# The last piece's expert groups fetch u and v as one row per slot

### Which function is being tuned?

```python
# t: 544 tokens x 1024; 8 heads, 16 experts per head and token, 16384 experts
q = (tb @ w_q); s = scores of q against 128 keys in each of two halves
sv, si = top_k(s, 16); fv, fi = top_k(all 256 sums of both halves, 16)
idx = the 16 experts (row numbers); g = softmax(fv)
act = gelu(einsum('thkd,td->thk', u_emb[idx], tb))
out = einsum('thk,thkd->td', g * act, v_emb[idx])
```

### Which lines change?

In groups 9 to 16 (the last piece, `WIDE` = 9) the u row and the v row of an expert come as one row of 8 KB from a new input `uv`, which holds both tables side by side. One gather per slot replaces the gather per slot and the gather per token. The rows land in a ring of 13 buffers of 1 MB, built from memory that the dense part no longer needs and from the old rings. The dot reads the left half. The right half stays in the buffer until the products: every four slots VectorE and ScalarE compute the gelu of these four columns, VectorE spreads the four columns of weights over `sel` (128x128), and TensorE takes the four right halves as moving data. The products sum over slots instead of over tokens, and the PSUM banks are 0 and 1, or 2 and 3, in turn. `h_stored` and `x_free` are new semaphores; `rows_by_token` is no longer called for these groups. Totals and flushes come one group earlier.

```diff
+WIDE = FIRST[-1]
+XRING = 13
...
+        xring = [WR[:, 0:INNER], WR[:, INNER:2 * INNER], HNR[:, 0:INNER], SCR[:, 0:INNER], SCR[:, 6656:6656 + INNER], hT,
+                 XR[:, KT * NMAX:KT * NMAX + INNER]] + [EXR[:, i * INNER:(i + 1) * INNER] for i in range(6)]
+        sw = sb("sw", [P, 2, 4 * GT])[:]
...
-                    sp.dma_start(a["prompt_h"], hT).then_inc(stored, 16)
+                    sp.dma_start(a["prompt_h"], hT).then_inc(h_stored, 16)
...
+            def wide_values(i, quad):
+
+                q, bank = (i - WIDE) * (SLOTS // 4) + quad, 2 * ((i - WIDE) % 2)
+                if q == 0:
+                    pe.wait_ge(sc_ready, 4 * len(PIECES))
+                    pe.wait_ge(q_ready, HS * len(PIECES))
+                if quad == 0 and i >= WIDE + 2:
+                    pe.wait_ge(evac_done, i - 1)
+                pe.wait_ge(sw_ready, q + 1)
+                for h in range(2):
+                    for c in range(4):
+                        v = xring[(4 * q + c) % XRING][:, D_MODEL + 512 * h:D_MODEL + 512 * (h + 1)]
+                        last = pe.matmul(ps[GT * c:GT * (c + 1), bank + h, :], sw[:, q % 2, GT * c:GT * (c + 1)], v,
+                                         start=quad == 0, stop=quad == SLOTS // 4 - 1)
+                last.then_inc(x_free, 1)
...
-                if s == 0 and 2 <= i <= NGR + 1:
+                if s == 0 and 2 <= i <= WIDE:
                     values(i - 2, 7)
-                if s and s % 4 == 0 and 1 <= i <= NGR:
+                if s and s % 4 == 0 and 1 <= i < WIDE:
                     values(i - 1, s // 4 - 1)
-                if s in (6, 10) and 2 <= i <= NGR + 1:
+                if i == WIDE and 3 <= s <= 10:
+                    values(i - 1, s - 3)
+                if s == 2 and WIDE < i <= NGR:
+                    wide_values(i - 1, SLOTS // 4 - 1)
+                if s >= 6 and s % 4 == 2 and WIDE <= i < NGR:
+                    wide_values(i, (s - 6) // 4)
+                if s in (6, 10) and 2 <= i <= WIDE + 1:
                     total(i - 2, (s - 6) // 4)
+                if s in (18, 22) and WIDE < i <= NGR:
+                    total(i - 1, (s - 18) // 4)
...
+                if i < WIDE:
+                    bank = V_BANK
+                    act.wait_ge(v_free, (i + 1) * (GT // 4))
+                else:
+                    bank = 2 * ((i - WIDE) % 2)
+                    act.wait_ge(x_free, (i - WIDE + 1) * (SLOTS // 4))
                 act.wait_ge(fin_mm, 2 * i)
-                act.activation(evac, ps[:, V_BANK:V_BANK + 2, :], ACT.Copy).then_inc(evac_done, 1)
+                act.activation(evac, ps[:, bank:bank + 2, :], ACT.Copy).then_inc(evac_done, 1)
+
+            def quad_tanh(i, quad):
+
+                cols = slice(4 * quad, 4 * quad + 4)
+                act.wait_ge(quad_in, (i - WIDE) * (SLOTS // 4) + quad + 1)
+                act.activation(gth[:, cols], g3[:, cols], ACT.Tanh, scale=GELU_S).then_inc(quad_th, 1)
...
-                if s == 1 and 2 <= i <= NGR + 1:
+                if s == 1 and 2 <= i <= WIDE + 1:
                     empty(i - 2)
+                if s == 17 and WIDE < i <= NGR:
+                    empty(i - 1)
                 if s == (28 if i in EDGE else 4) and i + 1 < NGR:
                     load_tokens(i + 1)
                 if i + 1 < NGR:
                     for j in range(2):
                         if s == (EDGE_SLOT + 4 + 8 * j if i in EDGE else 6 + 11 * j):
                             softmax_exp(2 * (i + 1) + j)
-                if s == 14 and i >= 2 and i - 2 in LAST_OF:
+                if s == 14 and 2 <= i <= WIDE + 1 and i - 2 in LAST_OF:
                     token_norm(LAST_OF[i - 2])
-                if s == 20 and i >= 2 and i - 2 in LAST_OF:
+                if s == 20 and 2 <= i <= WIDE + 1 and i - 2 in LAST_OF:
                     store(LAST_OF[i - 2])
-                if s == SLOTS - 1 and i < NGR:
+                if s == 26 and i > WIDE and i - 1 in LAST_OF:
+                    token_norm(LAST_OF[i - 1])
+                if s == 30 and i > WIDE and i - 1 in LAST_OF:
+                    store(LAST_OF[i - 1])
+                if s % 4 == 3 and WIDE <= i < NGR:
+                    quad_tanh(i, s // 4)
+                if s == SLOTS - 1 and i < WIDE:
...
+            def gather_x(i, s):
+
+                m = (i - WIDE) * SLOTS + s
+                if m == 0:
+                    pool.wait_ge(sc_mm, 4 * len(PIECES))
+                if s % TOPK == 0:
+                    pool.wait_ge(idx_ready, 2 * i + s // TOPK + 1)
+                if m == 5:
+                    pool.wait_ge(h_stored, 16)
+                if m == 7:
+                    pool.wait_ge(u_free, WIDE * SLOTS)
+                if m == 9:
+                    pool.wait_ge(v_free, WIDE * (GT // 4))
+                if m >= XRING:
+                    pool.wait_ge(x_free, (m - XRING) // 4 + 1)
+                pool.nop(nofuse=True)
+                pool.indirect_dma_start(xring[m % XRING], None, a["uv"],
+                                        bass.IndirectOffsetOnAxis(ap=gidx[:, i % 2, s:s + 1], axis=0)
+                                        ).then_inc(x_in[m % XRING], 16)
+
             for s in range(SLOTS):
                 gather_u(0, s)
-            for i in range(NGR):
+            for i in range(WIDE):
                 for t in range(GT):
                     gather_v(i, t)
-                    if i + 1 < NGR:
+                    if i + 1 < WIDE:
                         gather_u(i + 1, t)
+                    elif t % 4 == 3:
+                        gather_x(WIDE, t // 4)
+            for i in range(WIDE, NGR):
+                for s in range(GT // 4 if i == WIDE else 0, SLOTS):
+                    gather_x(i, s)
...
+                n, m = i * SLOTS + s, (i - WIDE) * SLOTS + s
+                if i < WIDE:
+                    dve.wait_ge(u_in[n % URING], (n // URING + 1) * 16)
+                    u = uring[n % URING]
+                else:
+                    dve.wait_ge(x_in[m % XRING], (m // XRING + 1) * 16)
+                    u = xring[m % XRING][:, 0:D_MODEL]
...
+            def quad_input(i, quad):
+
+                cols = slice(4 * quad, 4 * quad + 4)
+                z = act_z[:, i % 2, cols]
+                dve.wait_ge(u_free, i * SLOTS + 4 * quad + 4)
+                ch.link(dve.tensor_tensor(g1[:, cols], z, z, ALU.mult))
+                ch.link(dve.tensor_scalar(g1[:, cols], g1[:, cols], GELU_C, 1.0, ALU.mult, ALU.add))
+                dve.tensor_tensor(g3[:, cols], g1[:, cols], z, ALU.mult).then_inc(quad_in, 1)
+
+            def quad_weights(i, quad):
+
+                q, cols = (i - WIDE) * (SLOTS // 4) + quad, slice(4 * quad, 4 * quad + 4)
+                dve.wait_ge(quad_th, q + 1)
+                ch.link(dve.scalar_tensor_tensor(out=g1[:, cols], in0=gth[:, cols], scalar=1.0, in1=act_z[:, i % 2, cols],
+                                                 op0=ALU.add, op1=ALU.mult))
+                ch.link(dve.tensor_tensor(g1[:, cols], g1[:, cols], gw[:, i % 2, cols], ALU.mult))
+                if q >= 2:
+                    dve.wait_ge(x_free, q - 1)
+                dve.tensor_tensor(sw[:, q % 2, :].rearrange("p (c t) -> p c t", t=GT), bc1(cc("sel"), 4), bc(g1[:, cols], GT),
+                                  ALU.mult).then_inc(sw_ready, 1)
...
-                if s == 2 and 1 <= i <= NGR:
+                if s == 2 and 1 <= i <= WIDE:
...
-                    if s == first + step + 3 * gap + 1:
+                    if s == first + step + 3 * gap + 1 and i + 1 < WIDE:
                         rows_by_token(i + 1)
-                if s in (8, 12) and 2 <= i <= NGR + 1:
+                if s in (8, 12) and 2 <= i <= WIDE + 1:
                     flush(i - 2, (s - 8) // 4)
-                if s == 18 and i >= 2 and i - 2 in LAST_OF:
+                if s in (20, 24) and WIDE < i <= NGR:
+                    flush(i - 1, (s - 20) // 4)
+                if s == 18 and 2 <= i <= WIDE + 1 and i - 2 in LAST_OF:
                     final_norm(LAST_OF[i - 2])
+                if s == 28 and i > WIDE and i - 1 in LAST_OF:
+                    final_norm(LAST_OF[i - 1])
+                if s == 1 and WIDE < i <= NGR:
+                    quad_weights(i - 1, SLOTS // 4 - 1)
+                if s >= 5 and s % 4 == 1 and WIDE <= i < NGR:
+                    quad_weights(i, (s - 5) // 4)
                 if i < NGR:
                     if s == 0:
                         dve.wait_ge(tb_full[i % 2], 64 * (i // 2 + 1))
                     dot(i, s)
-                    if s == SLOTS - 1:
+                    if i >= WIDE and s % 4 == 3:
+                        quad_input(i, s // 4)
+                    elif s == SLOTS - 1:
                         gelu_input(i)
...
-        "u": g["peer_u"][0], "v": g["peer_v"][0],
+        "u": g["peer_u"][0], "v": g["peer_v"][0], "uv": np.concatenate([g["peer_u"][0], g["peer_v"][0]], 1),
```

(18 more changed lines are left out.)

### What did one profiled run look like?

How to read it: one execution, slowest core, us unless ns; L and a number is a source line. 1 busy time by engine, 2 the same in 40 slices (tenths; PEclk the granted TensorE clock), 3 DMA queues, 4 the chain that set the end, 5 groups by cost and what they waited for, 6 DMA issues and landing times.

```text
span 2501.4 us, 30796 instructions
## 1 busy us (share of the span) xinstructions
PE 1687.8 (67%) x10383; PEld 1166.6 (47%) x10383; DVE 1545.4 (62%) x3892; ACT 477.4 (19%) x1388; POOL 1209.9 (48%) x1096
## 2 busy tenths in 40 slices
PE   7899966676997998767998999923323333333334
PEld 7799865412886776645776676700000000000000
DVE  5634188877477538887667856367657657567440
ACT  3344233100243123321233401200000000000000
POOL 0000001154334534434445555587777787777773
PEclk9999988656999999888999999955666555565656
DMA  6387755299999998957999999999999999999996
GB/s 232 130 272 257 237 167 190 93 334 343 395 360 358 409 367 320 343 185 249 396 351 358 355 397 399 384 337 369 374 364 360 375 339 373 374 379 349 376 366 225
DMA packets 218028, 803.00 MB, mean 321 GB/s; under 512 B 25328, under 2 KB 25584, under 8 KB 214672
## 3 DMA queue, kind: packets, MB, share of 16 engines
q0 software_dynamic: 156672, 570.49, 61.4%
q1 hardware_dynamic: 57312, 219.39, 24.1%
q10 hardware_dynamic: 3888, 11.15, 1.6%
HBM read 779.88 MB, written 12.14 MB: 317 GB/s over the span
## 4 chain that ended last, share of the span: by engine, by line
PE 17%; DMA 13%; issue 9%; DVE 9%; POOL 8%; ACT 1%; POOLq 0%; DVEq 0%; SPq 0%
PE ps L446 8%; DMA s_exr<-in_v,s_gidxT 7%; DMA s_exr<-in_u,s_gidx 6%; PE ps L729 5%; POOL s_exr L1166 4%; POOL s_exr L1178 4%; DVE s_exr L1512 4%; PE ps L429 1%; PE ps L554 1%; PE ps L501 0%; DMA s_scr<-in_x 0%; DVE s_tk_eq L1490 0%; PE ps L739 0%; DVE s_tk_eq L1486 0%; DVE s_tk_sel L1492 0%
## 5 line engine op out<-in xcount | busy, mean ns | idle before, releaser
L1166 POOL DMA_INDIRECT s_exr<-in_u,s_gidx x544 | 584.7, 1075 | 985.5 <-DVE s_act_z L1512 470.0
L1512 DVE CUSTOM_DVE_ANT_0 s_exr<-s_exr,s_tbg 128x1024 f32<-128x1024 f32 x544 | 659.5, 1222 | 398.0 <-DMA s_exr<-in_u,s_gidx 395.1
L729 PE MATMUL ps<-s_exr,s_zb 128*32 128x512 f32 x2176 | 396.9, 863 | 546.9 <-DMA s_exr<-in_v,s_gidxT 546.9
L1178 POOL DMA_INDIRECT s_exr<-in_v,s_gidxT x544 | 621.2, 1142 | 282.1 <-issue 164.9
L446 PE MATMUL ps<-s_hnr,s_wr 128*128 128x128 f32 (+2 forms) x4224 | 711.3, 327 | 62.8 <-ACT s_hist_p L866 37.6
L446 PEld LDWEIGHTS ps<-s_hnr,s_wr 128*128 128x128 f32 x4224 | 641.1, 197 | 143.3 <-issue 87.2
L729 PEld LDWEIGHTS ps<-s_exr,s_zb 128*32 128x32 f32 x2176 | 79.5, 138 | 823.5 <-issue 822.7
L1223 DVE SCALAR_TENSOR_TENSOR s_scr<-s_scr,s_par 128x128 f32<-128x128 f32 (+2 forms) x288 | 122.9, 427 | 10.2
L429 PE MATMUL ps<-s_xr,s_wr 128*128 128x128 f32 (+2 forms) x768 | 127.0, 323 | 1.4 <-DMA s_wr<-in_wstream 1.3
L429 PEld LDWEIGHTS ps<-s_xr,s_wr 128*128 128x128 f32 x768 | 113.8, 192 | 21.0 <-issue 10.2
L995 ACT ACTIVATE s_tk_e<-s_tk_fv,s_tk_nm 128x16 f32<-128x16 f32 x34 | 10.5, 308 | 488.3 <-DVE s_tk_nm L1479 488.3
(11 more groups left out here) (260 smaller groups left out, 1856.9 us busy)
## 6 DMA issues: line engine op xcount, KB each, us to landing
s_wr<-in_wstream SPq DMA_DIRECT2D x360, 512.0 KB, 6.6
s_exr<-in_u,s_gidx POOLq DMA_INDIRECT x544, 6.6
s_exr<-in_v,s_gidxT POOLq DMA_INDIRECT x544, 7.0
s_tbg<-s_h2e ACTq DMA_DIRECT2D x36, 128.0 KB, 7.1
s_xr<-in_sample_h_in SPq DMA_DIRECT2D x4, 1024.0 KB, 8.5
s_scr<-in_sample_h_in SPq DMA_DIRECT2D x4, 1024.0 KB, 5.4
out_sample_h_out<-s_xr SPq DMA_DIRECT2D x4, 1024.0 KB, 6.5
out_sample_h_out<-s_scr SPq DMA_DIRECT2D x4, 1024.0 KB, 8.3
```

Source lines behind the costliest of these rows:

```text
L729: last = pe.matmul(ps[GT * c:GT * (c + 1), V_BANK + h, :], ZB[:, i % 2, 31 * t + 31:31 * t + 63], vring[(i * GT + t) % VRING][:, 512 * h:5 ...
L1166: pool.indirect_dma_start(uring[n % URING], None, a["u"], bass.IndirectOffsetOnAxis(ap=gidx[:, i % 2, s:s + 1], axis=0)).then_inc(u_in[n % ...
L1178: pool.indirect_dma_start(vring[n % VRING], None, a["v"], bass.IndirectOffsetOnAxis(ap=gidxT[:, i % 3, t:t + 1], axis=0)).then_inc(v_in[n ...
L1512: dve.tensor_tensor_reduce(out=u, in0=u, in1=tbg[:, i % 2, :], scale=1.0, scalar=0.0, op0=ALU.mult, op1=ALU.add, accum_out=act_z[:, i % 2, ...
```

### What were the times without the change?

| | |
|---|---|
| runs, median of 3 | 2502.25 us (2496.41 to 2505.7) |
| profiled execution, its own time | 2503.26 us |
| its span | 2501.4 us |
| TensorE, VectorE, ScalarE, GpSimd busy | 1687.8, 1545.4, 477.4, 1209.9 us |
| DMA moved over the span | 803.00 MB, mean 321 GB/s |

### Did it help?

Run time went down by 2.3%.

| | before | after |
|---|---|---|
| median of 8 runs | 2505.84 us (2496.41 to 2509.31) | 2446.83 us (2441.42 to 2450.67) |
| profiled execution, its span | 2503.26, 2501.4 us | 2443.64, 2441.8 us |

The ratio is 0.9769, with a 95% interval of 0.9754 to 0.9785: 2.3% faster, where 3.0% was forecast. The prediction said 2427 us and 2396 to 2488, so the time lies in the range, 20 us above the number.

A forecast was written before the change was run, and what follows sets the result against it. The prediction took transfers, slowed by a short queue, as the bound. Change-over until 1766, 247 rows x 2.59 (640) and 19.6 at the end gave a span of 2425.6 us, say 2427 us measured; range 2396 to 2488.

The forecast's parts named there:

- What bounds it: Last expert groups, 1700 to 2400 us: transfers set the pace, at 367 GB/s because a short queue doesn't hide latency.
- The rate: Groups 9 to 16: transfers at 405 GB/s, the mean of three backlogged stretches, so 2.59 us per slot of u and v.
- The change-over: From group 8's v gathers to wide rows: the tenth row flows from about 1766 us, bounds -21 or +19.
- The first pause: Group 8's v ring of eight fills until its weights exist: next v gather at 1706 us, engines stand some 10 us.
- 5 us for the quad held behind the first wide product: While group 8's remaining v rows are fetched: 5 us added for four v rows whose products wait behind group 9's first.
- 2 for x9: Ahead of the tenth 8 KB row: 2 us, since its gather waits for all of group 8's v.
- The ends: Behind the last landing, now that u and v end together: dot, input, tanh and weights added, 19.6 us instead of 16.6.
- Would the ring hold?: Thirteen buffers freed by fours: release takes 8.5 us, 12 with routing; nine buffers beyond, 23 us of transfers, cover it.
- VectorE: Groups 9 to 16: 2.23 us of work per slot, hidden under transfers of 2.59 with 0.36 to spare; busy near 85%.
- rival 3: Groups 9 to 16: VectorE becomes the bound, stalled by the round trip over ScalarE; 3.1 us per slot, 2553 us; chance 0.06.
- rival 1: Groups 9 to 16: the gathers' rate stays at 360 to 367 GB/s whatever the queue; 2490 to 2512 us; chance 0.12.
- Rival 2: Groups 9 to 16: half the gain, 2.72 to 2.83 us per slot, 2458 to 2486 us; chance 0.10.

The follow-up runs named there:

- half dots: The kernel before, with the dots of groups 9 to 16 over half the columns, the other half of each sum left out: 2445.61 us, ratio 0.9786.
- the slow issue: The kernel after, with a GpSimd memset and a wait for it ahead of each 8 KB-row gather from the tenth on: 2602.25 us, ratio 1.0415.

### Why the prediction held, and where it was off

**What bounds it: the right numbers, the wrong reading.** "Supply and drain are nearly equal, so no backlog forms" holds. But the prediction put the shortest gather, 1.24 us, against 1.28 us of transfer, and blamed the missing 12% on latency that a short queue doesn't hide. With half dots a gather of u lands only 7.9 us after its issue and yet more than half of the slices reach 408 GB/s or more, so a short queue wasn't what held the rate. The supply was in truth 1.458 us, fixed by issue and dots: the shorter dots raise the rate with rows of 4 KB, the slow issue lowers it with rows of 8 KB. The mean of all 480 gathers stood in the prediction's own text; it was the term to explain, and the minimum hid it.

**The rate.** 405 GB/s forecast, 409 measured from 1800 to 2400 us, and 404 from the tenth row's issue to the last landing (263.62 MB in 652.4 us). That it fits so well is partly luck. The 405 is the mean of stretches with rows of 4 KB. Rows of 8 KB bring 420 to 424, as the direct queue's 4% hinted, which the prediction saw and chose not to add; the token loads, for which the sum has no term, take it back. The term that was missing in the end is queue 10. The sum gave all 405 to the gathers; they moved 259.01 MB in the 652.4 us, 397 GB/s, so 247 rows took 652.4 us (1768.9 to the last dot at 2421.3) instead of 640: +12.4. Of this, queue 10's 4.33 MB are 10.7 us at 405 GB/s. The two versions without these loads gain about this size or more, 17 and 21 us, each give or take some 7.

**The change-over.** The tenth row was forecast for 1766 us and went at 1768.9: +2.9, inside its bounds. The first pause was right in place, cause and size: the next v gather was forecast for 1706 and went at 1706.10. Group 8's first v gather went 4.2 us earlier than in the kernel before (1676.57 for 1680.78), which isn't explained here; that was lost again in a wait of 3.79 us ahead of the fifth v gather, which the forecast's ten issues in a row leave out. "5 us for the quad held behind the first wide product" was mis-sized: GpSimd stood 11.56, for the held quad waited for a weight that stood behind a late row, and not just for its turn. "2 for x9" was 9.20. These two are 13.8 us over, and yet the way from 1706.1 to the tenth row took 62.8 us for 60. The sum let the units between flow at 1.33 us each, 51 us. GpSimd issued them in 62.8 - 11.56 - 9.20 = 42.0, and the engines went on with what was issued while it paused (272 GB/s in the dip, not none). That two errors nearly cancel is luck. This part is worked out from the timeline, not tested by itself.

**The ends.** Behind the last landing came 20.5 us for 19.6. Together: 2.9 + 12.4 + 0.9 = +16.2, from 2425.6 to the span of 2441.8. The other 4 of the 20 us lie between the profiled executions and the medians.

**Would the ring hold?** It does, but the prediction's room, "nine buffers lie beyond that quad, 23 us", is not spare in that measure: with nine buffers in all the gain is lost and more, with eleven it is whole. One term is missing there. A gather into a buffer that has just come free takes some 6 us to land even without a backlog (5.9 to 6.6 in the run with the slow issue). With it the 12 us of a routing spell become 18. Five rows of 2.6 us don't cover that, seven just do, and nine do with room. This is worked out, not tested by itself.

**VectorE and rival 3.** 2.16 us per slot measured for 2.23. Busy 77%, not the 85% named. The round trip over ScalarE didn't stall it, and even 59 us of added work cost only some 14. Rival 3 is false, though its cover is thin.

**Rivals 1 and 2 and the page.** The rate rose with landing at 17.3 us, so rival 1 fell. Rival 2 wanted 2.72 us per slot or more; 652.4 / 247 is 2.64. The rule cited from the Trainium skill, page "DMA: Bandwidth & Descriptors", section "Bandwidth", an HBM limit of some 358 GB/s for a core, isn't borne out with one core at work: 409 over 600 us, 420 to 424 between the token loads, all but 2% of it random rows of 8 KB from HBM. That section of the Trainium skill itself gives about 358 GB/s to a core when both cores of the pair stream, a condition that the prediction left out.

### What carries over to other kernels?

A DMA share near 1 doesn't mean that the engines move all they can: compare GB/s with the best stretch of the same trace, and divide the issuing engine's time by its gathers, by the mean and not by the shortest. Where GpSimd issues back to back, fetch more bytes per gather, and look at what VectorE runs meanwhile. When a ring of buffers is sized, count the landing of a gather into the freed buffer too. Once transfers are the bound, look for dips in slices of 1 us: here small copies on the same DMA engines cost more than their bytes, and an idle engine could take them.

### What did the hardware show?

- A gather of 128 rows costs GpSimd 0.94 us and 0.30 of issue whether a row has 4 or 8 KB.
- A gather that begins inside a dot (1.15 us) stands until its end and then takes about 0.9 us: 1.35 to 1.43 us in the mean. Halving the dots of a VectorE that was busy 63% of the time won the kernel before 52 us.
- On one core random rows of 4 KB stream at 409 to 410 GB/s where nothing disturbs them, and rows of 8 KB at 420 to 424. The DMA share reads 0.98 at 367 GB/s and 1.01 at 409.
- While 32x1024 copies from SBUF to SBUF run on the DMA engines beside a full gather queue, all queues together move 266 to 324 GB/s, for the 6 us or so that they take. In six groups such copies, some 3 MB, cost about 17 us.
